# Hybrid encoder step: the first unit of the output projection loaded earlier and split in place, mLSTM's state decay on ScalarE, another order on VectorE in the last tile

## The chip, the cores and the metric

The kernel runs on one core of a Trainium2 chip. The metric is the time of one execution on the device, in microseconds (us). Before the change the median of 3 runs is 2899.72 us (2899.23 to 2904.17).

A core has TensorE (PE: matmul; PEld is its weight load), VectorE (DVE), ScalarE (ACT), GpSimd (POOL) and SyncE (SP), which issues most of the DMAs. Each engine runs its own list of instructions in order; they wait for one another by semaphores.

## The reference, cut to what matters

Two layers, for 512 prompt tokens and 8 streams of 16 tokens (640 columns together), all in float32:

```
x += 0.5 * post1(SwiGLU_1(pre1(x)))
h = pre2(x); u = h @ W_in                                # one input projection, columns split among head groups
[MLA (8 heads) | mLSTM (4 heads) | HGRN2 (4 heads)]      # the mixers
x += post2(concat(mla, mlstm, hgrn2) @ W_out)            # the output projection, 1024 x 1024
x += 0.5 * post3(SwiGLU_2(pre3(x)))
```

The two recurrent mixers carry a state for each of the 8 streams. After a chunk it is

```
c_new = decay[..., None, None] * c + jnp.einsum('bshd,bshv->bhdv', kw, vc)     # mLSTM
n_new = decay[..., None] * n + jnp.sum(kw, axis=1)
s_new = jnp.exp(b_last)[..., None] * s + jnp.einsum('bshd,bshv->bhdv', kc * jnp.exp(b_last[:, None] - b), ic)   # HGRN2
```

The change is about the first term of each: a multiplication of the old state by one factor per row.

## The kernel before

**Weights.** Every large product is split in three: a float32 operand is written as high + low part, and high x high, high x low and low x high are accumulated (`three`, L584 to L586). Weights come in units. SyncE loads a unit of 1 MB into one of two slots of `RAW` (`load`, L452), ScalarE copies it into the high part `WH` (`split_hi`, L1258, whose instruction is recorded at the helper's L1249), VectorE subtracts that from the raw data into the low part `WL` (`split_lo`, L1705). TensorE starts a unit when its low part is there and the PSUM banks of the unit before last are drained (`begin`). The output projection has four units, each of 8 chunks of 12 matmuls; they are called units 0 to 3 in this text. VectorE copies a finished unit out of PSUM (L2257).

**The input of the output projection.** The mixers leave `Y`, 8 chunks of 128 rows. ScalarE copies chunk c into the high part (`high_of_y`, tile `xh`), VectorE makes the low part (`low_of_y`, L2243, tile `xl`), and TensorE waits for the low part of each chunk in unit 0.

**The recurrent part.** MLA's streams are interleaved with the level products of HGRN2 (`level`, L1976); the last of these raises `lv_sb`. Then `recurrent` goes over five tiles of 128 tokens: four of the prompt, and tile 4 (`PT_`) with the 8 streams. Per tile TensorE makes mLSTM's output (`mo_ps`) and HGRN2's (`ho_ps`); ScalarE squares the latter (`osq`, L1249), VectorE sums (L2188), ScalarE takes the inverse root (`orm`), and VectorE scales (`oo`, L2204, L2206). VectorE's mLSTM output of a tile begins with `den` (L2163).

**The states of the streams.** `CSS` (tile `css`, mLSTM) and `SS` (tile `ss`, HGRN2) are loaded by SyncE (L497) before tile 4. When tile 4's outputs have been made from them, GpSimd multiplies `css` and then `ss` in place, 16 instructions each (`decayed`, L2467), VectorE adds the new products from PSUM (`css` L2227, `ss` L2237), and SyncE and GpSimd store them. TensorE waits for the `css` update (`csu_sb`) before unit 0, since unit 0 writes to the PSUM banks that the update reads, and SyncE waits for it before it loads unit 1, since the second slot of `RAW` lies over tiles that are used until then. The loads of unit 2 stand on SyncE's list behind the stores of `css`.

**Memory.** Tiles that live at different times share addresses. The weight slots `W` lie over `DD0`, `QK0`, `DD1`, `LVL`, which the level products use, and the slot's low part is the second 2048 columns.

Of the kernel before, what the change touches and what calls it, by code (L numbers as in the profile page):

```python
# [141 lines left out]
def encoder(nc, A, O):  # L142
# [303 lines left out]
    def _(sp):  # L446
# [47 lines left out]
        def mixers(l):  # L494
# [33 lines left out]
            out_unit(l, 1)  # L528
# [1785 lines left out]
    def _(pool):  # L2314
# [134 lines left out]
        def recurrent(l):  # L2449
# [13 lines left out]
            def decayed(states, by):  # L2463

                for g in range(2):
                    for b in range(NSEQ):
                        ins = G.tensor_scalar(states[:, g, b, :], states[:, g, b, :], by[:, g, PT_ + b:PT_ + b + 1],  # L2467
# [79 lines left out]
```

## Time and profile before

| | |
|---|---|
| median of 3 runs | 2899.72 us (2899.23 to 2904.17) |
| profiled execution, its time | 2900.53 us |
| its span | 2898.7 us |
| TensorE busy | 2745.8 us, 95% of the span |
| VectorE, ScalarE, GpSimd busy | 43%, 31%, 14% |
| mean granted TensorE clock | 0.981 of full |
| DMA | 191.19 MB, 66 GB/s on average |

The profile comes from one execution. Busy time is the time in which an engine has an instruction running; matmuls are pipelined, so a busy TensorE is not a TensorE at its peak. PEclk is the clock that was granted to TensorE as a share of 2.4 GHz; 0.50 is the lower level, 1.2 GHz. Windows and timelines are in us from the start of the span. The part of layer 0 that this text is about lies at 850 to 940 us, the same part of layer 1 at 2280 to 2365 us.

### The profile page before, as it was taken

What the parts mean: (1) busy time and instruction counts of PE and PEld (TensorE: products, weight loads), DVE (VectorE), ACT (ScalarE), POOL (GpSimd) and SP (SyncE); (2) the same over time, 40 slices, a digit from 0 to 9 for tenths busy, and PEclk for the clock granted to TensorE, in tenths of its full rate; (3) what the DMA queues carried; (4) which work ended last, traced back from release to release, by engine and by line L of the source; (5) the groups of instructions that cost most, each with busy time, mean ns of one, the idle gap of its engine ahead of it and who ended that gap; (6) DMA issues with size and microseconds to landing.
All of it is one profiled execution on the core that took longest, in us unless ns stands there. A gap on an engine that the chain in (4) does not pass through costs nothing.

```text
span 2898.7 us, 45136 instructions
## 1 busy us (share of the span) xinstructions
PE 2745.8 (95%) x18648; PEld 2623.7 (91%) x18648; DVE 1249.7 (43%) x1695; ACT 888.6 (31%) x1182; POOL 401.1 (14%) x378
## 2 busy tenths in 40 slices
PE   6999999998998999999999999999989989999997
PEld 6999999895678899999989999999856888999997
DVE  3333333645765633333363323354466736332334
ACT  4221223415543422122332212233264424221222
POOL 0110011102135011001101001110122440100110
PEclk9999999999999999999999999999999999999998
DMA  3223223320015222321322222232101152222222
GB/s 112 73 62 88 82 56 89 80 53 10 18 27 97 59 73 62 89 82 56 89 59 72 66 80 79 57 100 76 27 7 31 37 102 59 72 66 80 78 58 75
DMA packets 367939, 191.19 MB, mean 66 GB/s; under 512 B 36477, under 2 KB 363472, under 8 KB 367822
## 3 DMA queue, kind: packets, MB, share of 16 engines
q1 hardware_dynamic: 363822, 179.07, 23.2%
q0 software_dynamic: 4000, 10.47, 1.4%
q8 instruction: 84, 1.38, 0.2%
q14 instruction: 33, 0.27, 0.0%
HBM read 183.58 MB, written 5.93 MB: 65 GB/s over the span
## 4 chain that ended last, share of the span: by engine, by line
PE 86%; DVE 6%; ACT 3%; issue 2%; POOL 2%; SPq 0%; DMA 0%; ACTq 0%; DVEq 0%; POOLq 0%
PE ps L584 25%; PE ps L586 25%; PE ps L585 25%; PE ps L819 2%; ACT w L1249 1%; PE ps L828 1%; POOL css L2467 1%; DVE w L1705 1%; PE ps L879 1%; DVE y L1794 1%; PE ps L947 1%; POOL ss L2467 1%; PE ps L861 1%; DVE at L1976 1%; PE ps L925 1%
## 5 line engine op out<-in xcount | busy, mean ns | idle before, releaser
L584 PE MATMUL ps<-xh,w 128*128 128x320 f32 x3456 | 1084.0, 314 | 56.9 <-DVE xl L1773 18.1
L585 PE MATMUL ps<-xl,w 128*128 128x320 f32 x3456 | 1077.4, 312 | 0.0
L586 PE MATMUL ps<-xh,w 128*128 128x320 f32 x3456 | 1077.3, 312 | 0.0
L584 PEld LDWEIGHTS ps<-xh,w 128*128 128x128 f32 x3456 | 657.5, 190 | 68.6 <-DVE xl L1773 25.3
L585 PEld LDWEIGHTS ps<-xl,w 128*128 128x128 f32 x3456 | 657.5, 190 | 0.3
L586 PEld LDWEIGHTS ps<-xh,w 128*128 128x128 f32 x3456 | 657.2, 190 | 0.0
L1705 DVE TENSOR_TENSOR w<-raw,w 128x2048 fp32r<-128x2048 f32 x180 | 418.5, 2325 | 426.7 <-ACT w L1249 426.7
L1249 ACT ACTIVATE w<-raw 128x2048 fp32r<-128x2048 f32 x181 | 345.2, 1907 | 483.2 <-PE ps L586 438.3
L584 PE MATMUL ps<-hh,w 128*128 128x320 f32 x1408 | 437.4, 311 | 1.0 <-DVE w L1705 1.0
L585 PE MATMUL ps<-hl,w 128*128 128x320 f32 x1408 | 435.1, 309 | 0.0
L586 PE MATMUL ps<-hh,w 128*128 128x320 f32 x1408 | 435.1, 309 | 0.0
L2320 POOL TENSOR_TENSOR hl<-ub,hh 128x640 f32 x88 | 138.8, 1577 | 1576.0 <-ACT hh L1249 1576.0
L1249 ACT ACTIVATE gb<-gb 128x640 f32<-128x640 f32 (+1 forms) x92 | 69.2, 752 | 791.4 <-DVE gb L1714 791.3
L1714 DVE TENSOR_TENSOR gb<-ps,r 128x640 f32<-128x640 f32 x88 | 72.5, 824 | 536.0 <-PE ps L586 536.0
L584 PEld LDWEIGHTS ps<-hh,w 128*128 128x128 f32 x1408 | 264.3, 188 | 2.7 <-DVE w L1705 2.1
L585 PEld LDWEIGHTS ps<-hl,w 128*128 128x128 f32 x1408 | 264.3, 188 | 0.6
L586 PEld LDWEIGHTS ps<-hh,w 128*128 128x128 f32 x1408 | 264.3, 188 | 0.0
L1249 ACT ACTIVATE gb<-y 128x640 f32 (+2 forms) x56 | 36.2, 660 | 257.3 <-DVE y L1735 164.2
L1735 DVE COPY y<-ps 128x640 f32 x32 | 26.4, 825 | 192.7 <-PE ps L586 192.7
L1249 ACT ACTIVATE hh<-ub 128x640 f32 (+1 forms) x88 | 65.1, 740 | 96.7 <-DVE ub L1721 96.7
L584 PE MATMUL ps<-w,xh 128*128 128x256 f32 x320 | 90.8, 284 | 0.0
L585 PE MATMUL ps<-w,xh 128*128 128x256 f32 x320 | 90.6, 283 | 0.0
(351 smaller groups left out, 2652.5 us busy)
## 6 DMA issues: line engine op xcount, KB each, us to landing
raw<-in_w_ffn_in_dram SPq DMA_DIRECT2D x178, 512.0 KB
raw<-in_w_ffn_out_dram SPq DMA_DIRECT2D x64, 384.0 KB
raw<-in_w_ffn_out_dram SPq DMA_DIRECT2D x64, 320.0 KB
raw<-in_w_in_dram SPq DMA_DIRECT2D x38, 512.0 KB
raw<-in_w_out_dram SPq DMA_DIRECT2D x16, 512.0 KB
out_dram<-xio SPq DMA_DIRECT2D x5, 512.0 KB, 3.1
xio<-in_x_prompt_dram SPq DMA_DIRECT2D x1, 2048.0 KB
y<-in_cache_ckv_dram POOLq DMA_DIRECT2D x8, 256.0 KB, 3.2
```

Source lines behind the costliest of these rows:

```text
L584: pe.matmul(out, wh, xh, start=first, stop=False)
L585: pe.matmul(out, wh, xl, start=False, stop=False)
L586: return pe.matmul(out, wl, xh, start=False, stop=last)
L819: mm = pe.matmul(PS[:, 6 + h % 2, at:at + w], k_, q_, start=True, stop=True)
L828: mm = pe.matmul(PS[:, half, 0:HALF], WUQ[:, c, h, :], CQ[:, c, half * HALF:(half + 1) * HALF], start=c == 0, stop=c == 1)
L861: pe.matmul(PS[:, 3 + n % 2, 0:(i + 1) * P], QT[:, h % 2, i * P:(i + 1) * P], KT[:, h % 2, 0:(i + 1) * P], start=True, stop=True).then_inc ...
L879: mm = pe.matmul(PS[:, 6 + n % 2, 0:P], PTB[:, n % 2, k * P:(k + 1) * P], VM[:, k, h // 2 * P:(h // 2 + 1) * P], start=k == 0, stop=k == i)
L1249: return nc.scalar.activation(out, in_, func, **kw)
L1705: V.tensor_tensor(WL[:, j % 2, :], RAW[:, j % 2, :], WH[:, j % 2, :].bitcast(F32), ALU.subtract)\
L1714: V.tensor_tensor(two(GB[:, j, :]), PS[:, 4 * j:4 * j + 2, 0:HALF], two(R[:, :]), ALU.mult)\
L2320: G.tensor_tensor(HL[:, bass.ds(2 * i + j, 1), :].rearrange("p a t -> p (a t)"), UB[:, j, :], HH[:, bass.ds(2 * i + j, 1), :].rearrange("p ...
L2467: ins = G.tensor_scalar(states[:, g, b, :], states[:, g, b, :], by[:, g, PT_ + b:PT_ + b + 1], None, ALU.mult)
```

## The change

Three things are done in each layer.

1. Unit 0 of the output projection is not loaded into `RAW` but into a new tile `WRAW`, which lies at the address of the low part of weight slot 0. SyncE issues the load when the last level product is done, ahead of the loads of the states; before it stood behind them and waited for two events of tile 4. ScalarE makes the high part within tile 1 of the recurrence, and VectorE subtracts in place.
2. The 16 multiplications of `css` move from GpSimd to ScalarE, where they stand behind chunk 0's high part and ahead of tile 4's `osq`. GpSimd keeps those of `ss`.
3. VectorE's low parts of chunks 1 to 7 come in one row behind the `css` update, and the `ss` update behind them.

```
@@ in the tiles
+    s_w.close()
+    s_w = ExitStack()
+    tile(s_w, "gap_wr", [P, 2048])
+    WRAW = tile(s_w, "wraw", [P, 2048])
@@ SyncE, mixers
             bring(ml_in, SELG[:, :, :], A["c_pair"])
+            sp.wait_ge(*lv_sb.nth(l, NLV - 1))
+            out_unit(l, 0, WRAW[:, :].rearrange("p (k n) -> p k n", n=256))
             sp.wait_ge(*css_zero.nth(l, 0))
...
-            sp.wait_ge(*mk_ps.nth(l, TILES - 1))
-            sp.wait_ge(*qg_sb.nth(l, TILES - 2))
-            out_unit(l, 0)
             sp.wait_ge(*cst_sb.nth(l, PT_ - 1))
...
-            out_unit(l, 1)
+            out_unit(l, 1, slot(1, KD, 256))
@@ ScalarE, recurrent
                 if t:
                     outputs(t - 1)
+                if t == 1:
+                    act.wait_ge(loaded[0], turn(l, WOUT, 0, 0))
+                    run(WH[:, 0, :], WRAW[:, :], ACT.Copy).then_inc(hi_ready, 1)
             act.wait_ge(*qm_sb.nth(l, 0))
             act.wait_ge(*mo_ps.nth(l, PT_ - 1))
             high_of_y(l, 0)
-            act.wait_ge(*lv_sb.nth(l, NLV - 1))
-            split_hi(l, WOUT, 0, 0)
+            act.wait_ge(*mo_ps.nth(l, PT_))
+            for g in range(2):
+                for b in range(NSEQ):
+                    ins = run(CSS[:, g, b, :], CSS[:, g, b, :], ACT.Copy, scale=DGB[:, g, PT_ + b:PT_ + b + 1])
+            ins.then_inc(cd_sb.sem, 1)
+            inverse_rms(PT_)
+            outputs(PT_ - 1)
             high_of_y(l, 1)
-            outputs(PT_ - 1)
-            inverse_rms(PT_)
@@ VectorE, recurrent
             mlstm_out(PT_)
-            split_lo(l, WOUT, 0, 0)
+            dve.wait_ge(hi_ready, unit(l, WOUT, 0, 0) + 1)
+            V.tensor_tensor(WL[:, 0, :], WRAW[:, :], WH[:, 0, :].bitcast(F32), ALU.subtract).then_inc(lo_ready, 1)
             hgrn_squares(PT_)
-            low_of_y(l, 1)
             hgrn_out(PT_)
...
-            for c in range(2, 4):
+            for c in range(1, 4):
                 low_of_y(l, c)
+        def wout(l):
+            for c in range(4, KD):
                 low_of_y(l, c)
             dve.wait_ge(*hup_ps.nth(l, 0))
             dve.wait_ge(*sd_sb.nth(l, 0))
@@ GpSimd, recurrent
-            pool.wait_ge(*mo_ps.nth(l, PT_))
-            held(pool)
-            decayed(CSS, DGB).then_inc(cd_sb.sem, 1)
             pool.wait_ge(*ho_ps.nth(l, PT_))
```

TensorE's list of instructions is the same. The order on the other engines, read from the built programs (each instruction with its line, output and inputs; the lines of the changed kernel are shifted by 3 to 9):

ScalarE from the high part of chunk 0 on, before. `xh<-y` are high parts, `w` is a weight's high part, `osq` and `orm` are HGRN2's inverse root of tile 4, `y<-ps` are outputs copied out.

```order
L1249 ACTIVATE xh<-y 128x640 [waits mo_ps,qm_sb]
L1249 ACTIVATE w<-raw 128x2048 [waits unit_done,loaded0,lv_sb]
L1249 ACTIVATE xh<-y 128x640
L1249 ACTIVATE y<-ps 128x4x128 [waits ot2_ps]
L1249 ACTIVATE osq<-ps 128x256 [waits ho_ps]
L1249 ACTIVATE orm<-orm,cols 128x4 [waits hrs_sb]
L1249 ACTIVATE orm<-orm 128x4 [waits act_chain]
L1249 ACTIVATE xh<-y 128x640 [waits csu_ps,mo_ps]
```

And in the changed kernel, from the same place.

```order
L1252 ACTIVATE xh<-y 128x640 [waits mo_ps,qm_sb]
L1252 ACTIVATE css<-css,dgb 128x130 [waits mo_ps]
L1252 ACTIVATE css<-css,dgb 128x130 x15
L1252 ACTIVATE osq<-ps 128x256 [waits ho_ps]
L1252 ACTIVATE orm<-orm,cols 128x4 [waits hrs_sb]
L1252 ACTIVATE orm<-orm 128x4 [waits act_chain]
L1252 ACTIVATE y<-ps 128x4x128 [waits ot2_ps]
L1252 ACTIVATE xh<-y 128x640
```

The weight's high part has gone from here, the 16 multiplications of `css` stand ahead of `osq`, and the copy of tile 3's outputs and chunk 1's high part have moved behind `orm`.

VectorE from the end of mLSTM's output of tile 4 (`hm`) to the first drained unit (`y<-ps`), before.

```order
L2172 TENSOR_TENSOR hm<-hm,og 128x256 [waits dve_chain]
L1705 TENSOR_TENSOR w<-raw,w 128x2048 [waits hi_ready]
L2188 TENSOR_REDUCE orm<-osq 128x4 [waits hsq_sb]
L2243 TENSOR_TENSOR xl<-y,xh 128x640 [waits xh_ready]
L2204 TENSOR_TENSOR oo<-ps,orm 128x256 [waits ot2_ps,hr_sb]
L2206 TENSOR_TENSOR oo<-oo,hgg 128x256 [waits dve_chain]
L2227 TENSOR_TENSOR css<-css,ps 64x16x65 [waits cd_sb,csu_ps]
L2227 TENSOR_TENSOR css<-css,ps 64x16x65
L2243 TENSOR_TENSOR xl<-y,xh 128x640 [waits xh_ready] x2
L2237 TENSOR_TENSOR ss<-ss,ps 64x16x64 [waits sd_sb,hup_ps]
L2237 TENSOR_TENSOR ss<-ss,ps 64x16x64
L2243 TENSOR_TENSOR xl<-y,xh 128x640 [waits xh_ready] x4
```

And in the changed kernel, with the split of unit 1 at its end.

```order
L2181 TENSOR_TENSOR hm<-hm,og 128x256 [waits dve_chain]
L2228 TENSOR_TENSOR w<-wraw,w 128x2048 [waits hi_ready]
L2197 TENSOR_REDUCE orm<-osq 128x4 [waits hsq_sb]
L2213 TENSOR_TENSOR oo<-ps,orm 128x256 [waits ot2_ps,hr_sb]
L2215 TENSOR_TENSOR oo<-oo,hgg 128x256 [waits dve_chain]
L2236 TENSOR_TENSOR css<-css,ps 64x16x65 [waits cd_sb,csu_ps]
L2236 TENSOR_TENSOR css<-css,ps 64x16x65
L2244 TENSOR_TENSOR xl<-y,xh 128x640 [waits xh_ready] x7
L2256 TENSOR_TENSOR ss<-ss,ps 64x16x64 [waits sd_sb,hup_ps]
L2256 TENSOR_TENSOR ss<-ss,ps 64x16x64
L1714 TENSOR_TENSOR w<-raw,w 128x2048 [waits hi_ready]
```

One low part has left the stretch ahead of the `css` update; seven now follow it in a row, and the `ss` update stands behind all of them, directly ahead of unit 1's split.

SyncE around the loads of the states, in the changed kernel; before, the two rows of `w_out` stood behind the loads of `ss`.

```order
L501 DMA selg<-in_c_pair_dram 128x256
L456 DMA wraw<-in_w_out_dram 128x8x128 [waits lo_ready,lv_sb]
L456 DMA wraw<-in_w_out_dram 128x8x128
L501 DMA css<-in_state_mlstm_c_dram 64x8x64 [waits css_zero]
L501 DMA css<-in_state_mlstm_n_dram 64x8x1
```

The load of unit 0 is now ahead of twelve loads of states on SyncE's list.

## Rows read from the trace of the kernel before

**Rows 1.** Waits of TensorE from 850 to 1040 us, in total, times, longest.

```profile
PE ps L584 <- DVE css L2227: 5.4, 1, 5.4
PE ps L584 <- DVE ub L1717: 3.0, 1, 3.0
```

**Rows 2.** Timeline of GpSimd, 890 to 914 us: start us, us, instruction.

```profile
890.64 12.33 POOL L2467 TENSOR_SCALAR css<-css,dgb 128x130 f32<-128x130 f32 x16
902.95 10.38 POOL L2467 TENSOR_SCALAR ss<-ss,ebl 128x128 f32<-128x128 f32 x16
```

**Rows 3.** Chain that ended last, 840 to 940 us: start us, us, what.

```profile
855.45 0.73 DVE at L1976
```

**Rows 4.** Timeline of TensorE, layer 0, 880 to 940 us.

```profile
899.63 0.41 PE L1162 MATMUL ps<-ident,hm 128*128 128x128 f32 x2 [2.66 <-issue]
...
905.61 0.63 PE L584 MATMUL ps<-xh,w 128*128 128x320 f32 x1 [5.35 <-DVE css L2227]
...
910.57 0.35 PE L584 MATMUL ps<-xh,w 128*128 128x320 f32 x1
...
916.80 0.41 PE L584 MATMUL ps<-xh,w 128*128 128x320 f32 x1 [1.63 <-DVE xl L2243]
```

**Rows 5.** Timeline of VectorE, layer 0, 880 to 940 us.

```profile
889.65 0.16 DVE L2163 SCALAR_TENSOR_TENSOR den<-ps,gt 128x4 f32<-128x4 f32 x1 [0.23 <-PE ps L1088]
...
903.07 2.48 DVE L2227 TENSOR_TENSOR css<-css,ps 64x1040 f32<-64x1040 f32 x2 [3.54 <-POOL css L2467]
...
913.44 2.45 DVE L2237 TENSOR_TENSOR ss<-ss,ps 64x1024 f32<-64x1024 f32 x2 [6.29 <-POOL ss L2467]
915.92 3.03 DVE L2243 TENSOR_TENSOR xl<-y,xh 128x640 fp32r<-128x640 f32 x4
...
924.14 1.49 DVE L2257 COPY y<-ps 128x1280 f32<-128x1280 f32 x1 [2.99 <-PE ps L586]
931.86 2.29 DVE L1705 TENSOR_TENSOR w<-raw,w 128x2048 fp32r<-128x2048 f32 x1 [6.23 <-ACT w L1249]
938.22 1.49 DVE L2257 COPY y<-ps 128x1280 f32<-128x1280 f32 x1 [4.07 <-PE ps L586]
```

**Rows 6.** Timeline of ScalarE, layer 0, 860 to 940 us.

```profile
878.92 0.38 ACT L1249 ACTIVATE osq<-ps 128x256 f32<-128x256 f32 x1 [2.72 <-PE ps L1131]
...
880.67 1.13 ACT L1249 ACTIVATE darg<-ps,gt 128x128 f32<-128x128 f32 x4
...
911.29 1.93 ACT L1249 ACTIVATE w<-raw 128x2048 fp32r<-128x2048 f32 x1 [7.75 <-DMA raw<-in_w_out_dram]
```

**Rows 7.** Timeline of ScalarE, layer 1, 2288 to 2400 us.

```profile
2316.53 0.38 ACT L1249 ACTIVATE osq<-ps 128x256 f32<-128x256 f32 x1 [0.86 <-PE ps L1140]
```

**Rows 8.** Timeline of VectorE, layer 1, 2288 to 2400 us.

```profile
2312.86 0.16 DVE L2163 SCALAR_TENSOR_TENSOR den<-ps,gt 128x4 f32<-128x4 f32 x1 [0.23 <-PE ps L1088]
...
2318.47 0.43 DVE L2206 TENSOR_TENSOR oo<-oo,hgg 128x256 f32<-128x256 f32 x1
2326.60 2.48 DVE L2227 TENSOR_TENSOR css<-css,ps 64x1040 f32<-64x1040 f32 x2 [7.70 <-POOL css L2467]
...
2356.28 2.29 DVE L1705 TENSOR_TENSOR w<-raw,w 128x2048 fp32r<-128x2048 f32 x1 [7.09 <-ACT w L1249]
2361.78 1.49 DVE L2257 COPY y<-ps 128x1280 f32<-128x1280 f32 x1 [3.21 <-PE ps L586]
```

**Rows 9.** Timeline of TensorE, layer 1, 2312 to 2331 us.

```profile
2329.14 0.64 PE L584 MATMUL ps<-xh,w 128*128 128x320 f32 x1 [8.37 <-DVE css L2227]
```

**Rows 10.** Windows: stretch, its us, busy PE, PEld, DVE, ACT, POOL, PEclk, DMA share, GB/s.

```profile
900.00:901.00 1.00, 0.26 (x3) 0.01 (x1) 0.00 (x0) 0.68 (x2) 1.00 (x3) 0.70 0.00 0
...
1009.00:1010.00 1.00, 1.00 (x7) 1.00 (x7) 0.43 (x1) 0.46 (x1) 0.00 (x0) 0.81 1.04 310
```

**Rows 11.** GpSimd's instructions of line L2467, both layers: duration ns min/median/max, starts.

```profile
L2467 POOL TENSOR_SCALAR css<-css,dgb x32: 606/618/2467, 890.6 to 2325.9; 128x130 f32<-128x130 f32 x32
L2467 POOL TENSOR_SCALAR ss<-ss,ebl x32: 592/602/1693, 903.0 to 2336.3; 128x128 f32<-128x128 f32 x32
```

More of the change, by code:

```diff
@@ L531, in mixers, with out_unit @@
                 bring(ml_stored, O["s_n"][l, :, h].rearrange("b (d a) -> d b a", a=1), CSS[rows, g, :, c + DK:c + AUG])
-        def out_unit(l, n):
+        def out_unit(l, n, dst):
             src = A["w_out"][l].rearrange("(k p) n -> p k n", p=P)
@@ L536, in out_unit @@
             load(unit(l, WOUT, n // 2, j), j,
-                 [(slot(j, KD, 256)[:, :, g * P:(g + 1) * P], src[:, :, n * 256 + g * P:n * 256 + (g + 1) * P])
+                 [(dst[:, :, g * P:(g + 1) * P], src[:, :, n * 256 + g * P:n * 256 + (g + 1) * P])
                   for g in range(2)])
@@ L542, in wout @@
             for n in range(2, OUT_UNITS):
-                out_unit(l, n)
+                out_unit(l, n, slot(n % 2, KD, 256))
         for dst, src in (
@@ L2228, in recurrent, with low_of_y @@
             ins.then_inc(csu_sb.sem, 1)
-            for c in range(2, 4):
+            for c in range(1, 4):
+                low_of_y(l, c)
+        def low_of_y(l, c):
+            dve.wait_ge(*xh_ready.nth(l, SPLIT_MIX + c))
+            V.tensor_tensor(XL[:, c, :], Y[:, c, :], XH[:, c, :].bitcast(F32), ALU.subtract)\
+                .then_inc(xl_ready.sem, 1)
+        def wout(l):
+            for c in range(4, KD):
                 low_of_y(l, c)
@@ L2238, in recurrent @@
             ins.then_inc(st_sb.sem, 1)
-        def low_of_y(l, c):
-            dve.wait_ge(*xh_ready.nth(l, SPLIT_MIX + c))
-            V.tensor_tensor(XL[:, c, :], Y[:, c, :], XH[:, c, :].bitcast(F32), ALU.subtract)\
-                .then_inc(xl_ready.sem, 1)
-        def wout(l):
-            for c in range(4, KD):
-                low_of_y(l, c)
             for n in range(OUT_UNITS):
@@ L2461, in of_streams @@
                 return ins
[L2463 to L2467, printed above, removed]
-                                              None, ALU.mult)
-                return ins
             pool.wait_ge(*uo_ps.nth(l, 0))
@@ L2488, in recurrent @@
                 store(O["p_hgrn"][l, 0, h], ST[rows, g, c:c + DK])
-            pool.wait_ge(*mo_ps.nth(l, PT_))
-            held(pool)
-            decayed(CSS, DGB).then_inc(cd_sb.sem, 1)
             pool.wait_ge(*ho_ps.nth(l, PT_))
             held(pool)
-            decayed(SS, EBL).then_inc(sd_sb.sem, 1)
+            for g in range(2):
+                for b in range(NSEQ):
+                    ins = G.tensor_scalar(SS[:, g, b, :], SS[:, g, b, :], EBL[:, g, PT_ + b:PT_ + b + 1], None, ALU.mult)
+            ins.then_inc(sd_sb.sem, 1)
             pool.wait_ge(*st_sb.nth(l, PT_))
```

## The prediction

> **What bounds the kernel now.** The page comes first: TensorE is busy 95% of the span and its clock is nearly always at the full level, so time can only be had where TensorE stands still or runs at the lower level. Its waits around the end of the mixers give the places. In layer 0 the longest is 5.4 us before the first matmul of the output projection, for VectorE's update of the mLSTM state (`css`) [rows 1]; in layer 1 it is 8.37 us [rows 9]. GpSimd's timeline says why: it multiplies `css` from 890.64 for 12.33 us and then `ss` for 10.38 [rows 2], and both VectorE updates start as these end.
>
> I call the four weight units of the output projection unit 0 to unit 3. In layer 0 TensorE does its last transposes of the mixers at 899.63, starts unit 0 at 905.61 and stands before chunk 4 for 1.63 us until 916.80 [rows 4]. VectorE updates `css` at 903.07 for 2.48 us (to 905.55), `ss` at 913.44, then does four low parts in 3.03 us; it drains unit 0 at 924.14 and unit 1 at 938.22 [rows 5]. So unit 0 takes 18.53 us and unit 1 14.08.
>
> **The start of unit 0.** It needs the `css` update, and that the decay. Now ScalarE decays, waiting only for mLSTM's last output, which VectorE picks up at 889.65 [rows 5]. The trace has no ScalarE instruction of 128x130 from SBUF with a scale by pointer. Nearest is `darg`, 128x128 with a pointer: four take 1.13 us [rows 6], and with some 0.38 us for one (as `osq` [rows 6]) they start (1.13-0.38)/3 = 0.25 apart. Low end 16 x 0.25 = 4.0 us, high end without overlap 16 x 0.38 = 6.1. I take 0.26, near the measured form: 4.16 us.
>
> The Trainium skill, "ScalarE: Activation LUTs", section "What ACT_TABLE_LOAD costs", gives an ACTIVATE with a pointer operand about 280 ns + 0.833 ns per element, of which 93 ns overlap with the next. That is an estimate of 295 ns apart, and the gain would be 0.6 us per layer smaller. The `darg` rows show less, and the sum goes by them.
>
> HGRN's tail now queues behind the decays on ScalarE: its input is there 3.67 us after mLSTM's output (2316.53 against 2312.86 [rows 7, 8]), the decays end after 4.16, so it is 0.5 us late. From `osq` to VectorE's second `oo` it takes 1.94 us (2316.53 to 2318.47 [rows 7, 8]). `css` starts 0.34 us behind that, with nothing left to wait for. Then 2.48 for the update and 0.06 to TensorE. Sum: 4.16 + 1.94 + 0.34 + 2.48 + 0.06 = 8.98 us after 889.65: unit 0 starts at 898.63 instead of 905.61, 6.98 us earlier. In layer 1 it is 2312.86 + 8.98 = 2321.84 instead of 2329.14 [rows 8, 9], 7.30 us. TensorE's own queue is no obstacle: it was through with all but the last transposes by 899.63 - 2.66 = 897.0 [rows 4], and these need `oo`, now done at about 896.2.
>
> **The clock.** The granted clock is 0.70 in 900 to 901 [rows 10] and 0.50 (the lower level, 1.2 GHz) after it; the fast spacing of matmuls is back at 910.57 [rows 4]. From 905.61 to 910.57 there are 19 matmuls; at 14.08/96 = 0.147 us they take 2.79 us, so the low level costs 2.17 us. Now TensorE works to about 897.4 and goes on at 898.6. The full level lasted through the 2.66 us ahead of 899.63 [rows 4, 10]. I take it as held: 2.17 us gained in each layer. Against it: the wait of 3.0 us for `ub` L1717 [rows 1] was followed by a fall, 0.81 in 1009 to 1010 [rows 10], when matmuls had already resumed.
>
> **Chunk 4.** Low parts 4 to 7 no longer stand behind `ss`: seven of them at 3.03/4 = 0.76 us run from 898.6 to 903.9. TensorE takes 12 x 0.147 = 1.76 us for a chunk, so each comes in time (chunk 4 ready 901.7, wanted 905.7). The pause of 1.63 us, 1.79 with the slow restart, goes. Unit 0 takes 18.53 - 2.17 - 1.79 = 14.57 us, to 913.20.
>
> **What is late next: unit 1.** Its load is issued at the end of the `css` update; ScalarE took it 5.7 us behind that (911.29 against 905.55) and needs 1.93 [rows 5, 6], so the high part is there at 906.3. The low part waits on VectorE behind the `ss` update, and that for GpSimd, which now starts at 893.3. Undisturbed it needs 16 x 0.602 = 9.6 us; but one `css` decay took 2467 ns instead of 618 and one of `ss` 1693 instead of 602 [rows 11], beside VectorE's split of 2.29 us and two low parts of 1.56: of such a stretch all but some 0.45 us is lost to GpSimd. The seven low parts cost it 5.3 - 0.45 = 4.85: ready at 907.8, `ss` update (2.45) to 910.2, split (2.29) to 912.5. TensorE wants it at 913.2: 0.7 us of slack, nothing paid.
>
> **Unit 2.** Its load is issued behind the stores of `css`, and its low part was ready at 931.86 + 2.29 = 934.15, 28.60 us after the `css` update's end; in layer 1 at 2356.28 + 2.29 = 2358.57, 29.49 after 2329.08 [rows 5, 8]. I let these move with the update: 898.57 + 28.60 = 927.17 and 2321.78 + 29.49 = 2351.27. TensorE ends unit 1 at 913.20 + 14.08 = 927.28 and 2321.84 + 28.65 = 2350.49: a tie in layer 0, 0.8 us of waiting in layer 1. The border between units 1 and 2 moves from 938.22 to 927.3 (10.9 us) and from 2361.78 [rows 8] to 2351.3 (10.5 us).
>
> **Edits that cost nothing.** The first load is moved forward to behind the last level product, 855.45 + 0.73 = 856.2 [rows 3]; at 5.7 us it is there at 862. The state loads behind it are wanted 24 us later. The split in place on ScalarE takes 1.9 of the 2.72 us for which it was idle before 878.92 [rows 6]; without that cover it would delay `osq`, and with it the recurrence, by up to 1.9 us. VectorE's part of the split runs at 891.1, where it used to wait for ScalarE. Low part 1 is ready 0.8 us after the start and wanted after 1.8. `ss` is multiplied earlier, not more.
>
> **The sum.** 10.9 + 10.5 = 21.4 us. The profiled execution took 2900.53 us, 1.83 more than its span and 0.81 more than the median shown; less 21.4 it is 2879.1, on the median's scale 2878.3. Both ties can only lose, so I say 2879. Behind unit 2 the same work follows and moves as a block.
>
> **Rivals.**
> - The clock falls all the same in the shorter pause. Unit 0 takes 16.74 us, TensorE ends unit 1 at 929.45 and 2352.66, behind both supplies: 8.8 + 9.1 = 17.9 us, 2882. For it the fall after 3.0 us, against it the level held through 2.66. 0.17.
> - The seven low parts keep GpSimd out for longer. If `ss` took the 12.33 us of `css` and the 5.3 on top, it would end at 910.9, unit 1's split at 915.7, 2.5 us late: 5 us in all, 2884. For it 2467 against 618 ns; against it, that 12.33 already holds such a stall. The Trainium skill, "GPSIMD Engine Reference", section "Specifications", says that GpSimd shares its SBUF interfaces with VectorE and contends with its instructions of two SBUF inputs, as the low parts are; by that rule moving them ahead of `ss` is a loss for `ss`, and rows 11 agree. 0.12.
> - The transfers do not move fully with the update (the stores of `ss` fall 1.3 us later among them than before), or the decays take the 6.1 us. 1.3 to 1.9 us per layer: 2882 to 2883. 0.10.
> - Slower: ScalarE now waits for the first weights ahead of the `osq` at 878.92. Every us by which they land after 877.0 delays all behind it. The gain is gone when they land 10.9 us later, at 888, 32 us after issue; at 895 each layer loses 7 us, 2914. Against: 1 MB needed 5.7 us. 0.02.
> - Nothing measurable: what follows unit 2 was bound by something that does not move, about 2896. Beyond the projection the waits show only 3.0 us and less [rows 1]. 0.04.
> - The forecast holds the remaining 0.55, own range 2876 to 2882.
>
> Range: 2875 to 2886. Low end: decays at 4.0 us, layer 1's supply in time, a stretch at the low level less later on. High end: the second and third rival together, with a us or two of the clock. A measurement can tell 0.2%, 5.8 us, from no change. All but the last two rivals are beyond it: faster 0.94, same 0.04, slower 0.02.
>
> **What would show it.** Right: 16 `css` instructions on ScalarE within 4 to 5 us; TensorE's wait for the `css` update 1 to 2 us in both layers; granted clock 1.00 through unit 0; no wait for `xl` at chunk 4; unit 0 drained some 14.6 us after its start; `w<-wraw` on ScalarE without a wait. Wrong: TensorE waits for `w` before unit 1, or over 1 us before unit 2; the clock shows 0.50 behind the pause; `osq` of tile 1 or later starts later against mLSTM's output than before.

## The result, and the profile after

The changed kernel takes 2882.9 us, the median of 7 executions (2878.54 to 2890.72), against 2899.23 us for the kernel before beside it (7 executions, 2896.54 to 2904.17). The ratio is 0.9942, 95% interval 0.9929 to 0.9955. It is 16.3 us faster; forecast were 20.7, to 2879. The same kernel measured again, in other executions, gave 2878.09 (first experiment), and the 12 executions together have a median of 2882.4.

The profiled execution took 2887.75 us, with a span of 2885.9 us and a mean granted clock of 0.984. TensorE is busy for 2744.3 us (2745.8 before): what went is nearly all idle time. It is 12.78 us below the profiled execution of before and 8.65 above the 2879.1 that the sum gave for it. This execution is the second slowest of the seven, so it shows more waiting than the median one.

Where TensorE waits, changed kernel, 850 to 1040 us (us in total, times, longest), which answers to [rows 1]:

```profile
PE ps L587 <- DVE ub L1726: 3.0, 1, 3.0
PE ps L587 <- DVE w L1714: 2.9, 2, 2.2
...
PE ps L587 <- DVE css L2236: 1.6, 1, 1.6
```

The 5.4 us for the `css` update are 1.6. A wait for `w` has grown from 0.2 us to 2.9: TensorE stands for the low part of a weight unit, for 2.2 us once. In layer 1, 2250 to 2460 us:

```profile
PE ps L587 <- DVE w L1714: 4.8, 2, 3.7
...
PE ps L587 <- DVE css L2236: 1.6, 1, 1.6
```

ScalarE in layer 0 (start us, us, instruction), against [rows 6]:

```profile
874.75 1.94 ACT L1252 ACTIVATE w<-wraw 128x2048 fp32r<-128x2048 f32 x1
877.62 0.38 ACT L1252 ACTIVATE osq<-ps 128x256 f32<-128x256 f32 x1 [0.93 <-PE ps L1134]
...
888.35 4.81 ACT L1252 ACTIVATE css<-css,dgb 128x130 f32<-128x130 f32 x16 [1.40 <-PE ps L1091]
893.06 0.36 ACT L1252 ACTIVATE osq<-ps 128x256 f32<-128x256 f32 x1
```

The high part of the new tile waits for nothing, and the `osq` behind it still waits 0.93 us for TensorE: it delays nothing. The 16 decays take 4.81 us, and tile 4's `osq` starts right behind them.

VectorE in layer 0, against [rows 5]:

```profile
888.35 0.16 DVE L2172 SCALAR_TENSOR_TENSOR den<-ps,gt 128x4 f32<-128x4 f32 x1 [0.23 <-PE ps L1091]
...
894.94 0.43 DVE L2215 TENSOR_TENSOR oo<-oo,hgg 128x256 f32<-128x256 f32 x1
895.28 2.48 DVE L2236 TENSOR_TENSOR css<-css,ps 64x1040 f32<-64x1040 f32 x2
897.79 5.52 DVE L2244 TENSOR_TENSOR xl<-y,xh 128x640 fp32r<-128x640 f32 x7
905.04 2.45 DVE L2256 TENSOR_TENSOR ss<-ss,ps 64x1024 f32<-64x1024 f32 x2 [1.74 <-POOL ss L2494]
907.53 2.29 DVE L1714 TENSOR_TENSOR w<-raw,w 128x2048 fp32r<-128x2048 f32 x1
912.20 1.49 DVE L2266 COPY y<-ps 128x1280 f32<-128x1280 f32 x1 [2.38 <-PE ps L589]
926.05 2.29 DVE L1714 TENSOR_TENSOR w<-raw,w 128x2048 fp32r<-128x2048 f32 x1 [12.36 <-ACT w L1252]
```

The update stands directly behind `oo`. Unit 1's low part is ready at 909.82, before unit 0 ends. Unit 2's is ready only at 928.34, since ScalarE's high part, and that is the transfer, came late.

TensorE in layer 0, against [rows 4]: the pause ahead of unit 0 and the one ahead of unit 2.

```profile
895.60 0.44 PE L1165 MATMUL ps<-ident,hm 128*128 128x128 f32 x2
895.87 0.38 PE L1167 MATMUL ps<-ident,oo 128*128 128x128 f32 x2
897.82 0.42 PE L587 MATMUL ps<-xh,w 128*128 128x320 f32 x1 [1.56 <-DVE css L2236]
...
928.40 0.42 PE L587 MATMUL ps<-xh,w 128*128 128x320 f32 x1 [2.16 <-DVE w L1714]
```

SyncE's list in layer 0, of before and then of the changed kernel, tells why unit 2 is late:

```profile
905.62 1.02 SPq L452 DMA_DIRECT2D raw<-in_w_out_dram  x2
906.76 8.34 SPq L497 DMA_DIRECT2D out_dram<-css  x8
915.14 13.36 SPq L452 DMA_DIRECT2D raw<-in_w_out_dram  x4
```

```profile
897.83 1.03 SPq L456 DMA_DIRECT2D raw<-in_w_out_dram  x2
898.97 11.21 SPq L501 DMA_DIRECT2D out_dram<-css  x8
910.24 12.23 SPq L456 DMA_DIRECT2D raw<-in_w_out_dram  x4
```

The load of unit 2 (the first two of the last row) is issued 9.6 us behind the `css` update in before (915.14 against 905.55) and 12.5 us in the changed kernel (910.24 against 897.76): the eight stores of `css` kept SyncE for 11.21 us instead of 8.34.

The granted clock stands behind the busy times. Before, it was 0.70 at 900 us [rows 10] and at the lower level until unit 0 had run for some 5 us:

```profile
905.00:906.00 1.00, 0.39 (x1) 0.39 (x2) 0.97 (x2) 0.00 (x0) 1.00 (x3) 0.50 0.00 0
910.00:911.00 1.00, 1.00 (x6) 1.00 (x6) 0.00 (x0) 0.00 (x0) 1.00 (x3) 0.68 1.24 258
```

In the changed kernel it held through the start of unit 0; in layer 1 it fell behind the wait ahead of unit 2.

```profile
897.00:898.00 1.00, 0.18 (x1) 0.18 (x2) 0.97 (x2) 0.97 (x3) 1.00 (x2) 1.00 0.00 0
898.00:899.00 1.00, 1.00 (x8) 1.00 (x9) 1.00 (x2) 1.00 (x3) 1.00 (x2) 1.00 0.07 16
```

```profile
2345.00:2346.00 1.00, 0.00 (x0) 0.00 (x0) 1.00 (x1) 0.00 (x0) 0.00 (x0) 1.00 0.00 0
2346.00:2347.00 1.00, 0.41 (x2) 0.41 (x2) 1.00 (x2) 0.00 (x0) 0.00 (x0) 0.82 0.00 0
2347.00:2348.00 1.00, 1.00 (x5) 1.00 (x5) 0.94 (x1) 0.03 (x1) 0.00 (x0) 0.50 0.08 18
```

### The profile page after: what moved, and what is told of

Read it like the earlier page. It is cut to its first block, busy times and chain, and to the rows that moved or that the text cites. A ratio compares the mean times of both kernels' runs of the same rounds, so it can differ in the third digit from the quotient of the medians.

```text
span 2885.9 us, 45132 instructions
## 1 busy us (share of the span) xinstructions
PE 2744.3 (95%) x18648; PEld 2622.4 (91%) x18648; DVE 1250.3 (43%) x1695; ACT 897.9 (31%) x1214; POOL 381.1 (13%) x346
## 4 chain that ended last, share of the span: by engine, by line
PE 85%; DVE 6%; ACT 3%; issue 2%; SPq 1%; DMA 1%; ACTq 0%; DVEq 0%
PE ps L587 25%; PE ps L589 24%; PE ps L588 24%; PE ps L822 2%; ACT w L1252 1%; DVE w L1714 1%; DMA raw<-in_w_out_dram 1%; PE ps L831 1%; PE ps L882 1%; SPq L501 1%; PE ps L950 1%; DVE y L1803 1%; PE ps L864 1%; DVE at L1985 1%; PE ps L928 1%
```

## The experiments

Eleven kernels were run, each for 5 to 12 executions beside the kernel before. Experiments 1 to 4, 5 to 8 and 9 to 11 were each measured together; the kernel before took 2899.73, 2899.66 and 2900.45 us there. The table is worked out from the traces, one execution each: unit 0's start in us behind VectorE's `den` of tile 4, unit 0's length (start to drain), and the draining of unit 2 behind `den`, for layer 0 / layer 1. Measuring from `den` leaves out what differs ahead of the change. Unit 0's length ends with VectorE's copy out of PSUM, and that stands behind unit 1's split: in four places (layer 1 of experiments 1, 6 and 8, layer 0 of experiment 11) the copy waited for a late split, and the length says nothing of TensorE's pace.

| kernel | median us | ratio (95%) | start | unit 0 | unit 2 drained |
|---|---|---|---|---|---|
| before | 2899.23 | | 15.96 / 16.28 | 18.53 / 18.56 | 62.65 / 63.00 |
| changed | 2882.90 | 0.9942 (0.9929 to 0.9955) | 9.47 / 9.47 | 14.38 / 14.38 | 54.43 / 57.56 |
| 1 as changed | 2878.09 | 0.9927 (0.9914 to 0.9940) | 9.94 / 9.47 | 15.93 / 14.66 | 54.95 / 54.52 |
| 2 unit 2 early | 2874.82 | 0.9910 (0.9898 to 0.9923) | 10.09 / 9.46 | 15.91 / 14.38 | 54.16 / 52.00 |
| 3 stores behind | 2877.10 | 0.9924 (0.9912 to 0.9937) | 10.11 / 9.46 | 15.85 / 14.39 | 54.12 / 52.01 |
| 4 no s_n stores | 2879.32 | 0.9919 (0.9906 to 0.9932) | 9.77 / 9.46 | 15.93 / 14.38 | 53.86 / 52.00 |
| 5 weights only | 2903.51 | 1.0008 (0.9999 to 1.0017) | 15.81 / 16.34 | 20.11 / 20.07 | 64.07 / 64.58 |
| 6 decay only | 2887.85 | 0.9951 (0.9938 to 0.9963) | 13.24 / 13.24 | 16.41 / 16.80 | 61.01 / 59.30 |
| 7 all but the decay | 2896.99 | 0.9986 (0.9977 to 0.9995) | 15.30 / 15.77 | 16.79 / 16.77 | 61.30 / 61.85 |
| 8 all but the order | 2887.13 | 0.9958 (0.9943 to 0.9973) | 11.63 / 11.38 | 17.09 / 16.33 | 60.86 / 57.49 |
| 9 unit 2 early, again | 2875.38 | 0.9914 (0.9901 to 0.9928) | 10.01 / 9.47 | 15.91 / 14.38 | 54.08 / 52.01 |
| 10 with idle matmuls | 2878.64 | 0.9924 (0.9910 to 0.9937) | 9.47 / 9.47 | 14.38 / 14.38 | 52.01 / 52.01 |
| 11 decays shared | 2879.66 | 0.9926 (0.9913 to 0.9940) | 8.86 / 8.86 | 16.05 / 14.39 | 53.39 / 51.41 |

### What is late: unit 2's load

**Experiment 1.** The changed kernel as it is.

> The changed kernel itself, as the yardstick for the three beside it. Both theories: 2879 to 2888, some 16 us less than before; unit 0 starts 9.47 us after VectorE picks up mLSTM's last output in both layers, and TensorE waits 1 to 4 us for the low part of unit 2 in each.

Measured: 2878.09 us (2876.29 to 2883.24). Its trace shows both faces of the clock: in layer 0 it fell ahead of unit 0, and unit 0 took 15.93 us; and the waits for `w` ahead of unit 2 were 0.7 and 1.6 us instead of 2.2 and 3.7. The 0.7 lies below the 1 us that I expected at least. So the waits are there in both traces, but their size differs from one execution to the next.

**Experiment 2.** Unit 2 is loaded in front of the stores of the prompt's mLSTM state, into the slot of `RAW` that the change has made free.

```
+            sp.wait_ge(*mk_ps.nth(l, TILES - 1))
+            sp.wait_ge(*qg_sb.nth(l, TILES - 2))
+            out_unit(l, 2, slot(0, KD, 256), free=True)
             sp.wait_ge(*cst_sb.nth(l, PT_ - 1))
...
-            for n in range(2, OUT_UNITS):
+            for n in range(3, OUT_UNITS):
```

> Unit 2 is loaded into the slot that unit 0 no longer uses, when tile 4's columns are free, ahead of all stores. Theory A (what was lost against the forecast is unit 2's load, which stands behind the stores of css on SyncE's list): TensorE's waits for w before unit 2 (2.2 and 3.7 us and the fall of the clock behind the longer one, some 2 us) go; 5 to 8 us less than the changed kernel, about 2875. Theory B (the transfers as a whole are late, whichever comes first): the wait moves to unit 3 or to unit 1, and the time stays within 2 us of the changed kernel. Theory C (the wait is a matter of single executions and no loss on average): same time, within 2 us.

**Experiment 3.** The stores of `css` stand behind unit 2's load.

```
             out_unit(l, 1, slot(1, KD, 256))
+            out_unit(l, 2, slot(0, KD, 256))
...
-            for n in range(2, OUT_UNITS):
+            for n in range(3, OUT_UNITS):
```

> Only the order on SyncE: unit 2's load directly behind unit 1's, and the stores of css behind both. Theory A: unit 2's low part is there some 14 us after the css update instead of 30.6 and 32.2, no wait before it; the stores now delay unit 3, which has 14 us more. 4 to 8 us less than the changed kernel. Theory B: unit 3's low part comes late in its turn, TensorE waits 2 to 4 us for it, and nothing is gained. Theory C: no difference.

**Experiment 4.** The stores of mLSTM's `s_n` are left out (that output is not written), and the loads stand where the change has them. The two waits on the count of stores are lowered from 256 to 192 per layer.

```
-                bring(ml_stored, O["s_n"][l, :, h].rearrange("b (d a) -> d b a", a=1), CSS[rows, g, :, c + DK:c + AUG])
```

> Leaves out the four stores of the normaliser column per layer (s_n is not written: 2 KB each, in 512 pieces of 4 bytes). If it is these small pieces that hold the queue (transfer rate 20 to 60 GB/s for 8 us at full share of the DMA engines), SyncE's stores take 4 us instead of 11, unit 2's load is issued 6 us earlier and the wait before unit 2 goes: 4 to 8 us less than the changed kernel. If it is the sheer number of transfers or the stores of ss, the rate stays low and the wait remains at over 1 us; time within 2 us.

Measured: 2874.82, 2877.10 and 2879.32 us. In all three traces units 0, 1 and 2 are drained 14.07 to 14.09 us apart and TensorE waits for no `w` ahead of units 1 and 2, in both layers. Three edits of a different kind, an earlier load, the same load ahead of the stores, and fewer stores, remove the wait alike, so it is SyncE's order around these stores that makes unit 2 late. Its low part was ready 23.2 to 24.8 us behind the `css` update in all three, not 14 as expected for experiment 3: there the transfer is no longer what ends last, and ScalarE reaches unit 2's high part only behind `gb<-y`, which needs the drained unit 0. That is early enough. SyncE without `s_n`:

```profile
897.51 1.03 SPq L456 DMA_DIRECT2D raw<-in_w_out_dram  x2
898.65 3.92 SPq L501 DMA_DIRECT2D out_dram<-css  x4
902.62 8.59 SPq L456 DMA_DIRECT2D raw<-in_w_out_dram  x4
```

The four other stores take 3.92 us, not 11.21: the four of `s_n` hold SyncE for some 7 us, though they carry 2 KB each. They go out as pieces of one float. In the stretch in which they are moved the DMA engines are at their busiest and move next to nothing. The last two columns are the DMA share, which is the time of all packets over that of 16 engines and can pass 1, and GB/s; the changed kernel first, then the same stretch without `s_n`:

```profile
906.00:907.00 1.00, 1.00 (x9) 1.00 (x8) 0.99 (x2) 0.00 (x0) 0.00 (x0) 1.00 1.85 19
907.00:908.00 1.00, 1.00 (x9) 1.00 (x8) 0.97 (x2) 0.00 (x0) 0.00 (x0) 1.00 1.50 13
```

```profile
906.00:907.00 1.00, 1.00 (x9) 1.00 (x8) 0.99 (x2) 0.00 (x0) 0.00 (x0) 1.00 1.15 338
907.00:908.00 1.00, 1.00 (x9) 1.00 (x8) 0.97 (x2) 0.00 (x0) 0.00 (x0) 1.00 1.00 250
```

In time the three are not told apart from experiment 1 one by one: the intervals overlap. For experiment 2 a second measurement settles it (experiment 9).

### What each part of the change brings

**Experiment 5.** The first part alone: unit 0 through `WRAW`, decays on GpSimd, VectorE's order of before (with the split in place).

```
@@ of the kernel before
+            sp.wait_ge(*lv_sb.nth(l, NLV - 1))
+            out_unit(l, 0, WRAW[:, :].rearrange("p (k n) -> p k n", n=256))
...
-            split_lo(l, WOUT, 0, 0)
+            dve.wait_ge(hi_ready, unit(l, WOUT, 0, 0) + 1)
+            V.tensor_tensor(WL[:, 0, :], WRAW[:, :], WH[:, 0, :].bitcast(F32), ALU.subtract).then_inc(lo_ready, 1)
```

> The kernel before with part 1 alone (unit 0 loaded behind the last level product, split in place). The css decay on GpSimd stays what ends last before unit 0, so theory A expects nothing: within 2 us of before, 2898. Rival (the wait for the weights, 5.2 us of ScalarE in layer 0, was part of the path): osq of tile 4 comes 3 us earlier in layer 0, 3 us gained.

Measured: 2903.51 us, ratio 1.0008 (0.9999 to 1.0017): no gain. The waits of 880 to 950 us:

```profile
PE ps L587 <- DVE css L2232: 7.9, 1, 7.9
PE ps L587 <- DVE xl L2248: 1.9, 1, 1.9
```

The `css` update still waits for GpSimd, and what was done earlier has only made that wait longer, 7.9 us instead of 5.4. The clock was at the lower level up to 907 us and once more from 913 to 918, where before it had stayed up, and unit 0 took 20.1 us. The pause at chunk 4 is there as before.

**Experiment 6.** The second part alone: the decays on ScalarE, in front of the high part of unit 0, which stays where it was.

```
@@ of the kernel before, ScalarE (and GpSimd without css)
+            act.wait_ge(*mo_ps.nth(l, PT_))
+            for g in range(2):
+                for b in range(NSEQ):
+                    ins = run(CSS[:, g, b, :], CSS[:, g, b, :], ACT.Copy, scale=DGB[:, g, PT_ + b:PT_ + b + 1])
+            ins.then_inc(cd_sb.sem, 1)
             act.wait_ge(*lv_sb.nth(l, NLV - 1))
             split_hi(l, WOUT, 0, 0)
```

> The kernel before with part 2 alone: the 16 multiplications of css on ScalarE ahead of the old place of unit 0's split. They take 4.8 us, then split, chunk 1, copy, osq follow one after the other: the css update can start some 11 us after mLSTM's output, unit 0 13.6 us after it instead of 16.0 and 16.3. Theory A: 2.4 us gained in each layer, 5 us in all, 2894; and ss no longer behind css, so the wait before chunk 4 shrinks (1.6 us each more): 2891. Rival (the decay alone is what counts): 12 us or more of the 16 gained.

Measured: 2887.85 us, ratio 0.9951. The decays alone bring 14 us by the ratio, more than either figure of the theory; the rival was right about the size, though unit 0 started 13.24 us behind `den`, near the 13.6 of the theory. The traces account for less: from `den` to unit 2's drain the two layers are 1.6 and 3.7 us shorter, of the 9.1 us between the two profiled executions. 4.4 us lie between the two stretches, where the clock fell less often in this trace, and no run shows whether the decays have a part in that.

```profile
PE ps L1162 <- DVE oo L2211: 3.6, 1, 3.6
PE ps L584 <- DVE w L1710: 2.9, 1, 2.9
PE ps L584 <- DVE css L2232: 1.3, 1, 1.3
```

Now HGRN2's tail is what TensorE waits for: ScalarE has the decays, unit 0's high part (1.90 us) and chunk 1's ahead of `osq`, which starts 7.62 us behind `den` (898.13 against 890.51), where the changed kernel has 4.71. That is what the first and third part are good for, once the second is made. No wait for `xl` is left at chunk 4 in either layer: with `ss` decayed earlier, the pause has gone without the new order.

**Experiment 7.** All but the second part: GpSimd decays `css` again.

```
@@ of the changed kernel, GpSimd (and ScalarE without them)
+            pool.wait_ge(*mo_ps.nth(l, PT_))
+            held(pool)
+            for g in range(2):
+                for b in range(NSEQ):
+                    ins = G.tensor_scalar(CSS[:, g, b, :], CSS[:, g, b, :], DGB[:, g, PT_ + b:PT_ + b + 1], None, ALU.mult)
+            ins.then_inc(cd_sb.sem, 1)
```

> The changed kernel with part 2 undone: css multiplied by GpSimd again. The start of unit 0 falls back to 16 us after mLSTM's output and the clock falls again; the order keeps ss out of chunk 4's way, 1.8 us in each layer. Theory A: 3 us better than before, 2896. GpSimd then ends ss only some 12 us after the css update, with seven low parts against it, and unit 1's low part comes at about the end of unit 0; up to 2 us of that lost again.

Measured: 2896.99 us, ratio 0.9986 (0.9977 to 0.9995), 4 us. GpSimd, in answer to [rows 2]:

```profile
889.09 11.65 POOL L2489 TENSOR_SCALAR css<-css,dgb 128x130 f32<-128x130 f32 x16
900.73 12.73 POOL L2495 TENSOR_SCALAR ss<-ss,ebl 128x128 f32<-128x128 f32 x16
```

`ss` takes 12.73 us beside the seven low parts, as in the changed kernel (12.74), and 10.4 beside two. The pause at chunk 4 is gone, unit 0 takes 16.8 us instead of 18.5, and it starts 0.5 to 0.7 us earlier. A part of that is lost again in waits of 0.8 and 0.9 us for `w`: unit 2 is drained 1.35 and 1.15 us earlier behind `den`.

**Experiment 8.** All but the third part: low part 1 is ahead of `oo` again, and low parts 4 to 7 stand behind the `ss` update.

```
@@ of the changed kernel, VectorE
             hgrn_squares(PT_)
+            low_of_y(l, 1)
             hgrn_out(PT_)
...
-            for c in range(1, 4):
+            for c in range(2, 4):
                 low_of_y(l, c)
+            ss_update(l)
```

> The changed kernel with part 3 undone: low part 1 ahead of oo, the ss update ahead of low parts 4 to 7. Low part 1 stands between the sum and oo for 0.4 us at most (ScalarE's orm takes as long). The ss update waits for GpSimd: 892.2 + 9.6 and one stall of the lower parts 2 and 3, ready 5 us after the css update, low part 4 then 8.2 us after unit 0's start, where TensorE wants it after 7.1: 1.1 to 1.5 us of waiting in each layer. On the other side GpSimd is not kept out, and the ss update is done 2 to 3 us earlier. As unit 2's supply is what TensorE waits for anyway (2.2 and 3.7 us), theory A expects the same time as the changed kernel within 2 us: the pause only moves. Rival (parts are additive): 3 us slower.

Measured: 2887.13 us, ratio 0.9958. That is some 5 us above the 12 executions of the changed kernel, so theory A (within 2 us) is not borne out. I had put the effect on the start of unit 0 at 0.4 us at most, and it is 2: the start is at 11.63 and 11.38 us. And the wait of 1.1 to 1.5 us for low part 4 that I expected is in neither layer: TensorE waits for no `xl`. VectorE shows why the start is late.

```profile
895.98 0.42 DVE L2197 TENSOR_REDUCE orm<-osq 128x4 f32<-128x256 f32 x1 [1.56 <-ACT osq L1252]
898.11 1.01 DVE L2256 TENSOR_TENSOR xl<-y,xh 128x640 fp32r<-128x640 f32 x1 [1.72 <-ACT xh L1252]
899.04 0.41 DVE L2213 TENSOR_TENSOR oo<-ps,orm 128x256 f32<-128x256 f32 x1
```

ScalarE now makes chunk 1's high part behind `orm` and a copy, so VectorE stood 1.72 us for it with `oo` behind. The two edits, ScalarE's order and VectorE's, belong together. The third part is worth 5 us against the first measurement of the changed kernel (0.9958 against 0.9942, the intervals overlap) and 9 against the second (0.9927). What the traces show of it is the start of unit 0, 2 us earlier in each layer, and the clock, which in layer 0 of this trace is at the lower level from 901 to 909 us. The pause at chunk 4 is no part of it, since it had gone with the decays.

### What is left

**Experiment 9.** Experiment 2 once more.

> The same kernel as the earlier run with unit 2's load ahead (unit 2 goes into RAW slot 0 in front of the stores of the prompt's mLSTM state), once more as the base of the next two. Theory (unit 2's supply and its waits are removed, the rest is the changed kernel): 2875 us again, 24 to 26 us under the kernel before, TensorE waits for no w between units, units 1 and 2 drained 14.08 us apart in both layers. In layer 0 the granted clock falls in the pause before unit 0 in some executions; where it does, unit 0 takes 15.9 us, else 14.4. Rival (the earlier 2874.82 was the spread of the run): 2878 to 2880, as the changed kernel itself.

Measured: 2875.38 us (2874.72 to 2879.03). Both measurements together have 10 executions from 2870.56 to 2879.05, median 2875.3, against 12 of the changed kernel from 2876.29 to 2890.72, median 2882.4. Unit 2's early load is worth some 7 us by these medians; beside experiment 1, in the same group of runs, experiment 2 was 3.3 us faster.

**Experiment 10.** Three idle matmuls in the pause ahead of unit 0, on top of experiment 9.

```
             outputs(PT_)
+            spin(PS[:, 4, :], 3)
             pe.wait_ge(*csu_sb.nth(l, 0))
```

> As the kernel with unit 2's load ahead, with three idle matmuls (spin, 128x512, no result used; the rows show about 0.4 us for one at the full level) behind TensorE's last transposes of tile 4 and ahead of its wait for the css update, so that TensorE has no idle stretch of 1.6 to 1.7 us there. Theory (the fall of the granted clock at 896 us in layer 0 is set off by that pause): PEclk 1.00 through unit 0 in both layers, unit 0 14.4 us instead of 15.9 in layer 0, TensorE's wait for css 0.5 us or less, and the start of unit 0 unchanged at 9.5 us behind VectorE's den: 1.5 us less in a profile with the fall and nothing in one without it, so 0 to 1.5 us on the median, 2873.5 to 2875. Rival (the fall depends on what TensorE did in the microseconds before, when its matmuls were short and partly waited, or on the rest of the chip; the pause is only where it shows): the clock still reads 0.5 in 896 to 900 and the time is that of the kernel without the idle matmuls. Rival (an idle matmul of 0.4 to 0.8 us at the lower level runs into the start of unit 0): up to 0.8 us later start per layer, 2876.

TensorE, layer 0:

```profile
895.42 0.90 PE L660 MATMUL ps<-spin 128*128 128x512 f32 x3
897.23 0.42 PE L591 MATMUL ps<-xh,w 128*128 128x320 f32 x1 [0.91 <-DVE css L2241]
```

and its clock:

```profile
896.00:897.00 1.00, 0.32 (x2) 0.00 (x0) 1.00 (x1) 0.97 (x3) 1.00 (x3) 1.00 0.00 0
897.00:898.00 1.00, 0.77 (x5) 0.77 (x6) 0.97 (x3) 1.00 (x2) 1.00 (x2) 1.00 0.00 0
898.00:899.00 1.00, 1.00 (x9) 1.00 (x8) 1.00 (x3) 1.00 (x3) 1.00 (x1) 1.00 0.37 111
```

In this trace the clock held, unit 0 took 14.38 us in both layers and started where it did without them (9.47 us), the wait for `css` was 0.91 us and not 0.5 or less, and unit 2 was drained 2.07 us earlier than in experiment 9. But the time is 2878.64 us, not below 2875.38, with overlapping intervals. From unit 2 of layer 0 to `den` of layer 1 this trace has 1360.7 us and that of experiment 9 has 1356.3: the clock fell more often elsewhere. One trace can't show that the idle matmuls held it, since it also held without them in the profiled changed kernel; and that they save time is not shown.

**Experiment 11.** Four of the 16 decays on VectorE ahead of its split, 12 left on ScalarE, on top of experiment 9.

```
@@ ScalarE
-                for b in range(NSEQ):
+                for b in range(2 * g, NSEQ - 2 + 2 * g):
@@ VectorE
+            for g in range(2):
+                for b in (0, 1) if g else (NSEQ - 2, NSEQ - 1):
+                    ins = V.tensor_scalar(CSS[:, g, b, :], CSS[:, g, b, :], DGB[:, g, PT_ + b:PT_ + b + 1], None, ALU.mult)
+            chain.link(ins)
```

> As the kernel with unit 2's load ahead, with 4 of the 16 multiplications of css on VectorE, behind mLSTM's output of tile 4 and ahead of its part of unit 0's split, and 12 left on ScalarE. Theory (ScalarE's 16 at 0.295 us each end 1.2 us after HGRN2's output is there, and that sets the start of unit 0): 12 take 3.6 us, osq starts about 3.7 us behind den instead of 4.9, the css update and unit 0 start 0.8 to 1.2 us earlier (8.3 to 8.7 us behind den instead of 9.46), 2 us in all for the two layers: 2873. Rival (VectorE becomes late: four multiplications of 130 columns at 0.2 us and the split of 2.3 us end behind osq, so the sum of squares waits): 0 to 0.4 us per layer, 2874 to 2875. Rival (the shorter wait also moves the start of GpSimd's ss, which then meets more of VectorE's work, unit 1's low part late): TensorE waits for w before unit 1, which takes back the gain.

Measured: unit 0 starts at 8.86 us in both layers, 0.6 earlier and not 0.8 to 1.2. ScalarE is done with `osq` at 894.43, but VectorE's four take 0.88 us and its split ends at 894.98, so the sum of squares waits for VectorE itself.

ScalarE's twelve:

```profile
890.38 3.64 ACT L1256 ACTIVATE css<-css,dgb 128x130 f32<-128x130 f32 x12 [1.39 <-PE ps L1095]
```

The time is 2879.66 us, no better than experiment 9 and rather worse (0.9926 against 0.9914, intervals overlapping). In layer 0 unit 1's transfer came late in this execution (its high part at 20.63 us behind `den`, 15.78 in experiment 9), and TensorE waited 1.7 us for it. Unit 0's 16.05 us in the table are this same lateness and not the clock, which read 1.00 there: its copy out of PSUM stands directly behind the late split.

```profile
912.97 2.29 DVE L1718 TENSOR_TENSOR w<-raw,w 128x2048 fp32r<-128x2048 f32 x1 [2.87 <-ACT w L1256]
915.29 1.49 DVE L2274 COPY y<-ps 128x1280 f32<-128x1280 f32 x1
```

Whether the late transfer comes from the earlier start or by chance stays open; of 0.6 us in a layer nothing can be measured anyway.

## Why the prediction was right, and where it was off

The mechanism was the one forecast: with the decays off GpSimd, unit 0 starts 6.5 to 6.8 us earlier behind `den`, and the pause at chunk 4 and the lower clock in unit 0 are gone from the profiled execution. The gain fell short by 4 us on the median (2882.9, forecast 2879, own range up to 2882), mainly at the supply of unit 2: with that made early, experiments 2 and 9 come to 2875, below the forecast.

**The start of unit 0: right in kind, 0.49 us too early.** Forecast 8.98 us behind `den`, measured 9.47 in both layers. The failing term is the decays' spacing. I took 0.26 us from `darg`; 16 took 4.81 us, which with 0.38 for one is (4.81 - 0.38)/15 = 0.295, and twelve in 3.64 us give 0.296. That is the estimate worked out from the Trainium skill, "ScalarE: Activation LUTs", "What ACT_TABLE_LOAD costs", and here it was better than the nearest row, `darg`, whose source is PSUM and which has 128 columns, not 130 from SBUF. The other terms held: `osq` to `oo` 1.88 us (1.94), 0.34, 2.48 and 0.06. In layer 0 of experiments 1 to 4 and 9 it was 9.77 to 10.11, where the clock was about to fall.

**The clock: held in the profiled execution, not in every one.** It read 1.00 through unit 0 in both layers, and unit 0 took 14.38 us against 14.57 forecast. In layer 1 it held in every kernel that has all three parts. In layer 0 it fell in five traces of eight: experiments 1 to 4 and 9, with unit 0 at 15.9 us. So the first rival came true in 5 of 16 places, all in layer 0, and in no trace in both layers; I gave it 0.17. It went with 1.5 us more in unit 0, against 2.17 forecast, and with a start 0.3 to 0.6 us later.

**Chunk 4: right, for more than one reason.** No wait for `xl` is left in unit 0. The forecast put this down to the new order; experiment 8, without it, has none either, and neither has experiment 6. The earlier decay of `ss` is enough, and so is the order with GpSimd's late one (experiment 7).

**Unit 1: right, for a smaller price.** GpSimd's `ss` took 12.74 us beside the low parts, not 14.45. Over the undisturbed 9.6 it lost 3.1 us. Put down to the 5.52 us of low parts alone, that is 0.57 of their time, not all but 0.45 us. The low part was ready at 909.82, forecast 912.5; the slack was 2.4 us, not 0.7. The second rival, in which unit 1 comes late, did not come true. The rule beside it (the Trainium skill, "GPSIMD Engine Reference", "Specifications") has its direction right (10.4 us beside two low parts, 12.7 beside seven), but the price was too small to matter.

**Unit 2: the step that failed.** I let its low part move with the `css` update, 28.60 and 29.49 us behind it. It was ready 30.58 us behind it in layer 0 (928.34 - 897.76) and 32.16 in layer 1, and TensorE waited 2.16 and 3.74 us where 0 and 0.8 were forecast. In layer 1 the clock fell behind the wait (in experiments 2 to 4, without the wait, it reads 1.00 there) and unit 2 ran for 15.92 us instead of 14.38; unit 3's low part was late too, 0.7 and 1.1 us. The account: 0.49 less 0.19 and 2.16 for layer 0, 0.49 less 0.19 and 2.94 for layer 1, 1.54 for the clock and 1.8 for unit 3 are 9.0 us, against the 8.65 that the profiled execution missed. That they agree so well is in part luck: the stretch ahead of `den` in layer 0 was 1.3 us shorter than before, and small differences elsewhere, which this sum leaves out, make up for it.

Why it failed: I took one sample per layer for a constant. With the stores ahead of unit 2's load as in before, the same distance was 30.6 and 30.7 us in experiment 1, and in experiments 5 to 8, of which the fifth has the order and the late update of before, 31.2 to 33.4. The distance goes with the time for which the eight stores kept SyncE: 8.34 and 9.72 us in the profile of before, with 28.6 and 29.5; 10.1 and 10.2 in experiment 1, with 30.6 and 30.7; 12.1 and 12.5 in layer 0 of experiments 6 and 5, with 33.4 and 33.2. The profile of before had the two shortest of all, and there a longer one would have cost little: TensorE wanted unit 2's low part only 4 us after it was ready (934.15 against 938.2). A distance that nobody waits for shows neither its spread nor its price. Experiments 2 to 4 show the cause: the load stands behind SyncE's issuing of the stores, of `s_n`'s above all. The third rival said that the transfers would not move fully, at 1.3 to 1.9 us a layer, but by GpSimd's stores of `ss`. That mechanism is not shown, and without `s_n` the wait is gone with those stores in place; its size was a little short of the 2.0 and 2.7 us by which the distance grew. One of the signs that were named for a wrong forecast, over 1 us of waiting ahead of unit 2, did show.

**The parts.** The sum did not say what each part is worth alone. By the ratios it is: the load 0, the decays 14 us, load and decays with the old order 12, load and order without the decays 4, and all three 17 in the first measurement and 21 in the second. In time the parts add up as well as can be told, 4 and 14 being 18. In the start of unit 0 they do not: in layer 0 load and order without the decays move it by 0.7 us, the decays alone by 2.7, all three by 6.5, since each takes away a wait behind which the next one stands. The fastest version that was run is the changed kernel with unit 2's load in front (experiments 2 and 9), 25 us below the kernel before.

## What to carry to other kernels

A transfer or an operation that is on time today has a slack, and before its consumer is moved forward the slack has to be compared with the spread of the supply, not with one sample of it. When the engine in front of a wait is made faster, look at the queue that issues the transfer after next: here a few stores in one-float pieces, standing ahead of a weight load, took back 2 to 5 us of the 11 that a layer was to gain. And an edit is judged with the others in place: load and order moved the start of unit 0 by 0.7 us while GpSimd had the decays, and by 3.8 us (13.24 to 9.47) once ScalarE had them.

## What the hardware showed beyond that

- Four stores of 2 KB in pieces of 4 bytes held SyncE for some 7 us (8 stores in 11.21 us, 4 without them in 3.92), and with them the DMA share was 1.24 to 1.95 at 13 to 31 GB/s (905 to 909 us), without them 1.00 to 1.15 at 250 to 338 (905 to 908 us).
- The issue of the same eight stores took from 8.34 to 12.82 us in different executions and kernels. What sets this was not found.
- In the executions in which the clock fell ahead of unit 0 in layer 0, HGRN2's output of tile 4 reached GpSimd 4.9 to 5.5 us behind `den`; where it held, this was 3.85, and 4.52 in experiment 10. It was late while the rows of TensorE's matmuls and the granted clock showed nothing yet. Why is open.
- Where the clock falls differs between executions of one kernel, at some ten places; the stretch from unit 2 of layer 0 to tile 4 of layer 1 took 1355.9 to 1362.2 us in these traces, with the same instructions. That spread of 6 us is more than the 3.9 by which the forecast missed the median.
